# Even and odd tokens in separate tiles, dilated attention scores within a tile, and a different use of the held weight buffer

## The edit

Tile 0 now holds the even tokens and tile 1 the odd ones, so partition n of tile t is token 2n + t. Groups 1 and 2 look back by multiples of 4 and 16, so their queries meet keys of their own tile only: each of the two tiles has scores with 256 keys in group 0, and with 128 in groups 1 and 2. A head has six score products as before, of 2 x 256 and 4 x 128 columns in place of 3 x 256 and 3 x 128. Group 0 uses one half of TensorE's rows and groups 1 and 2 the other (group 1 had shared the half of group 0). A row of the softmax has 512 elements in either tile, where it had 768 and 384. There are eight transposes for a head in place of nine. The value products are the same in number, with 4 x 256 and 8 x 128 columns for a pair of heads in place of 6 x 256 and 6 x 128. The convolution and the scan run over time, so their input is put back in order as it leaves PSUM (a stride of two), and the scan's result is read in that stride, in two operations. Masks, the input and the output are laid out to match.

The order in which expert buffers are filled at first stays, but not the doubles they get: the held buffer takes double 3 (`HELD`), and double 0 lies in a ring buffer. A later double waits for the earlier one of its buffer, so double 9 waits for double 0, 10 for 1 and 11 for 2, where they waited for 1, 2 and 3; from 12 on nothing changes.

```diff
 DOUBLES = NE * 3
-SLOT_USES = [len(range(1 + j, DOUBLES, RING)) for j in range(RING)] + [1]
+HELD = 3
+
+
+def slot_of(d):
+    return d if d < HELD else ONCE if d == HELD else (d - 1) % RING
+
+
+SLOT_USES = [sum(slot_of(d) == j for d in range(DOUBLES)) for j in range(RING + 1)]
 M_UNITS = NE * 6
...
+        halves = [wide[:, 2 * j:2 * j + 2, :].rearrange("p s n -> p (s n)") for j in range(3)]
+        ring = [raws[:, 2:4, :].rearrange("p s n -> p (s n)"), halves[0], s03[:, 24:24 + 2 * UCOL], halves[1], halves[2]]
         ring += [raws[:, 4:6, :].rearrange("p s n -> p (s n)"), vat[:, D:D + 2 * UCOL],
                  raws[:, 0:2, :].rearrange("p s n -> p (s n)"), lru_full32[:, :]]
...
             def load_double(flow, d, row):
-                j = (d - 1) % RING if d else ONCE
+                j = slot_of(d)
                 eng.dma_start(ring[j], experts[ds(row + d, 1), :, :].rearrange("o p n -> (o p) n")
                               ).then_inc(flow.unit_in[j], 16)
 
...
             def load_rest(flow, before, row, first):
 
                 for d in range(first, DOUBLES):
-                    if d:
-                        eng.wait_ge(flow.unit_used, before + 2 * (d + 1))
+                    if d != HELD:
+                        earlier = d - RING if d - RING > HELD else d - RING - 1
+                        eng.wait_ge(flow.unit_used, before + (AHEAD + 2 * (earlier + 1)))
                     load_double(flow, d, row)
...
                         load_first(l, 6)
                     if u == 41:
                         eng.wait_ge(w_used, l * W_UNITS + (38 + SLOTS))
-                        load_first(l, 0)
+                        load_first(l, HELD)
                 eng.wait_ge(pv_done, l * 4 + 4)
                 load_first(l, 7)
-                for u, j in ((W_UNITS - 3, 1), (W_UNITS - 1, 8)):
+                for u, j in ((W_UNITS - 3, 0), (W_UNITS - 1, 8)):
                     eng.wait_ge(low_ready, l * W_UNITS + (u + 1 + SLOTS))
                     load_first(l, j)
                 for u in range(W_UNITS - SLOTS, W_UNITS):
                     eng.wait_ge(w_used, l * W_UNITS + (u + 1 + SLOTS))
-                    load_first(l, 3 + u % SLOTS)
+                    load_first(l, (1, 4, 5)[u % SLOTS])
                 eng.wait_ge(h2_low, l * 4 + 4)
                 load_first(l, 2)
...
-                            nc.scalar.activation(upad[:, c0:c0 + 4, 3:3 + S],
-                                                 pair[b][:, :].rearrange("p (c n) -> p c n", c=4), ACT.Copy
-                                                 ).then_inc(u_ready, 1)
+                            nc.scalar.activation(in_time(upad[:, c0:c0 + 4, 3:3 + S]), by_tile(pair[b][:, :]),
+                                                 ACT.Copy).then_inc(u_ready, 1)
                             for c in range(4):
-                                ins = nc.scalar.activation(conv[:, c0 + c, :], pair[b][:, c * S:(c + 1) * S],
+                                ins = nc.scalar.activation(conv[:, c0 + c, :].rearrange("p (n t) -> p t n", t=NT),
+                                                           pair[b][:, c * S:(c + 1) * S].rearrange(
+                                                               "p (t n) -> p t n", t=NT),
                                                            ACT.Identity,
                                                            scale=cur[:, C_CW + 24 + c0 + c:C_CW + 25 + c0 + c],
                                                            bias=cur[:, C_CB + c0 + c:C_CB + c0 + c + 1])
...
-                                pr = probs[:, 0:768] if t == 1 else probs[:, 768:1152]
...
+                                pr = probs[:, 512 * (1 - t):512 * (2 - t)]
...
-                            nc.scalar.activation(pT[:, h % 2, :], pS[:, 0:1152], ACT.Copy).then_inc(pT_ready, 1)
+                            nc.scalar.activation(pT[:, h % 2, :], pS[:, 0:1024], ACT.Copy).then_inc(pT_ready, 1)
...
                             for t in (1, 0):
-                                w = S if t else P
-                                cols = slice(0, 768) if t else slice(768, 1152)
-                                sc = slice(0, S) if t else slice(S, S + P)
-                                pr = probs[:, cols]
+                                pr = probs[:, 512 * (1 - t):512 * (2 - t)]
                                 chain.link(nc.vector.scalar_tensor_tensor(
-                                    pr.rearrange("p (g n) -> p g n", g=GROUPS),
-                                    pS[:, :].rearrange("p (g n) -> p g n", g=GROUPS)[:, :, sc], HD ** -0.5,
-                                    mask[:, :, S - w:S], ALU.mult, ALU.add))
+                                    pr.rearrange("p (b n) -> p b n", b=2),
+                                    pS[:, 0:1024].rearrange("p (b n) -> p b n", b=2)[:, :, t * S:(t + 1) * S],
+                                    HD ** -0.5, mask[:, t, :, :], ALU.mult, ALU.add))
                                 nc.vector.tensor_reduce(nmax[:, t:t + 1], pr, AX.X, ALU.max, negate=True
                                                         ).then_inc(max_ready, 1)
                             for t in (1, 0):
-                                pr = probs[:, 0:768] if t else probs[:, 768:1152]
+                                pr = probs[:, 512 * (1 - t):512 * (2 - t)]
...
-                            nc.vector.scalar_tensor_tensor(s2[:, cols], s0[:, cols], 0.5, rec[:, cols],
-                                                           ALU.mult, ALU.mult).then_inc(lru_full, 1)
+                            for t in range(NT):
+                                mixed, gate = (by_tile(a[:, cols])[:, :, t, :] for a in (s2, s0))
+                                ins = nc.vector.scalar_tensor_tensor(
+                                    mixed, gate, 0.5, in_time(rec[:, cols].rearrange("p (c n) -> p c n", c=4))[:, :, t, :],
+                                    ALU.mult, ALU.mult)
+                            ins.then_inc(lru_full, 1)
...
-                    turn, slot = divmod(6 * i + j - 1, RING) if i or j else (0, ONCE)
+                    d = 6 * i + j
+                    slot = slot_of(d)
+                    turn = sum(slot_of(e) == slot for e in range(d))
                     eng.wait_ge(flow.unit_in[slot], (n * SLOT_USES[slot] + (turn + 1)) * 16)
...
-                        for t, g in ((1, 0), (1, 2), (1, 1), (0, 2), (0, 0), (0, 1)):
-                            c = 4 * g + head // 2
-                            row = ((head + g // 2) % 2) * HD
-                            hp = slice(row, row + HD)
-                            col, w = (g * 512, S) if t else (g * 512 + S, P)
-                            ins = mm(pS[:, col:col + w], qT[hp, c, t * P:(t + 1) * P], kT[hp, c, 0:w],
-                                     start=True, stop=True)
+                        for t in (1, 0):
+                            for g in range(GROUPS):
+                                c = 4 * g + head // 2
+                                row = ((head + (g > 0)) % 2) * HD
+                                hp = slice(row, row + HD)
+                                tile = slice(t * P, (t + 1) * P)
+                                if g:
+                                    col, w, keys = 512 + t * S + (g - 1) * P, P, tile
+                                else:
+                                    col, w, keys = t * S, S, slice(0, S)
+                                ins = mm(pS[:, col:col + w], qT[hp, c, tile], kT[hp, c, keys],
+                                         start=True, stop=True)
                         ins.then_inc(qk_done, 1)
...
-                            for blk in range(9):
-                                g, part = (blk // 2, 1 + blk % 2) if blk < 6 else (blk - 6, 0)
-                                ins = nc.tensor.transpose(pS[:, (3 * g + part) * P:(3 * g + part + 1) * P],
+                            for blk in range(8):
+                                t, part = 1 - blk // 4, blk % 4
+                                ins = nc.tensor.transpose(pS[:, (2 * part + t) * P:(2 * part + t + 1) * P],
                                                           probs[:, blk * P:(blk + 1) * P], ident[:, :])
                             ins.then_inc(pT_done, 1)
 
...
                                 eng.wait_ge(aT_low, l * 4 + c)
-                            for kb in range(2):
-                                for g in range(GROUPS):
-                                    for a in range(2):
-                                        h = 2 * c + a
-                                        ins = mm(pO[a * HD:(a + 1) * HD, kb * P:S],
-                                                 v[:, kb, g * 512 + h * HD:g * 512 + (h + 1) * HD],
-                                                 pT[:, a, (3 * g + 2 * kb) * P:(3 * g + 2 + kb) * P],
-                                                 start=kb == 0 and g == 0, stop=kb == 1 and g == GROUPS - 1)
```

(65 more changed lines are left out.)

## The computation

```python
DILATED_GROUPS = ((128, 1), (512, 4), (2048, 16))     # (window, dilation), 8 heads of 64 each
h = rmsnorm(x, norm1)
q, k, v, u, g_lru, merge_logits = jnp.split(h @ w_in, cuts, axis=-1)
q, k = apply_rope(q, cos, sin), apply_rope(k, cos, sin)
for gi, (window, dilation) in enumerate(DILATED_GROUPS):
    # query t attends to keys t - j*dilation, j = 0..window//dilation
    o, lse = dilated_window_attention(q[:, :, gi], k[:, :, gi], v[:, :, gi], window, dilation)
alpha = jax.nn.softmax(jnp.stack(lses, axis=0), axis=0)       # over the three groups
attn = jnp.einsum('gbsh,gbshe->bshe', alpha, jnp.stack(outs, axis=0))
u_conv = sum(u_pad[:, j:j + S] * conv_w[j] for j in range(4)) + conv_b    # causal, over time
rec = rg_lru(u_conv, lru_wa, lru_ba, lru_wx, lru_bx, lru_lambda)          # a scan over time
lru_out = jax.nn.gelu(g_lru) * rec
gates = jax.nn.sigmoid(merge_logits + b_merge).reshape(B, S, 2, D_MODEL)
x = x + (gates[:, :, 0] * (attn @ w_proj_attn) + gates[:, :, 1] * (lru_out @ w_proj_lru)) @ w_out
h2 = rmsnorm(x, norm2)
x = x + moe_ffn(h2, ...)     # 16 SwiGLU experts (1024 -> 512 -> 1024), two of them for each token
```

## Where the time went without the edit

| what | before |
|---|---|
| median of 3 runs | 1067.06 us |
| the profiled execution, its own time | 1067.03 us |
| its span in the profile | 1064.9 us |
| PE busy | 1039.1 us, 98% of the span |
| DVE busy | 521.9 us, 49% |
| ACT busy | 399.5 us, 38% |
| read from HBM | 299.34 MB |
| mean granted TensorE clock | 0.996 of full speed |

### Its profile

The page is one execution under the profiler, slowest core; times in us unless marked ns, Lnnn a source line. Parts: engine busy times, 40 slices in busy tenths (PEclk is TensorE's granted clock), DMA queues, the critical chain, the costliest instruction groups (busy, mean ns, idle before and its releaser), DMA issues.

```text
span 1064.9 us, 14225 instructions
## 1 busy us (share of the span) xinstructions
PE 1039.1 (98%) x6092; PEld 725.9 (68%) x6092; DVE 521.9 (49%) x735; ACT 399.5 (38%) x532; POOL 8.0 (1%) x24
## 2 busy tenths in 40 slices
PE   7999999999999999999999999999999999999996
PEld 7988889999883434343398888999998734343432
DVE  6859857756751111111187697587566511111112
ACT  5675446654421111111175744475543211111112
POOL 0000000000000000000000000000000000000000
PEclk9999999999999999999999999999999999999999
DMA  9444544345978999999955355333478899999994
GB/s 352 169 150 163 192 161 157 118 152 206 375 316 320 427 429 425 430 426 428 390 200 193 123 195 200 128 116 154 159 259 364 325 376 426 428 427 426 430 427 178
DMA packets 28871, 301.41 MB, mean 283 GB/s; under 512 B 3200, under 2 KB 3840, under 8 KB 4992
## 3 DMA queue, kind: packets, MB, share of 16 engines
q1 hardware_dynamic: 28080, 296.73, 69.5%
q10 hardware_dynamic: 720, 3.67, 0.9%
HBM read 299.34 MB, written 1.05 MB: 282 GB/s over the span
## 4 chain that ended last, share of the span: by engine, by line
PE 87%; DMA 6%; DVE 3%; issue 1%; ACT 1%; SPq 0%; DVEq 0%; POOL 0%; ACTq 0%; POOLq 0%
PE pS L1250 27%; PE pair L1129 8%; PE pair L1131 8%; PE pair L1130 8%; PE pair L1166 7%; PE pair L1167 7%; PE pair L1168 7%; DMA vat<-experts 3%; DMA wide<-experts 3%; PE pair L1178 2%; PE pS L1339 2%; PE pO L1189 2%; PE pS L1352 1%; PE pO L1426 1%; PE pO L1409 1%
## 5 line engine op out<-in xcount | busy, mean ns | idle before, releaser
L686 DVE TENSOR_TENSOR split<-raws,split 128x2048 fp32r<-128x2048 f32 x86 | 196.6, 2290 | 109.7 <-ACT split L372 109.6
L372 ACT ACTIVATE split<-raws 128x2048 fp32r<-128x2048 f32 x86 | 164.6, 1917 | 34.0 <-PE pair L1168 15.7
L1129 PE MATMUL pair<-split,act_h 128*128 128x512 f32 x352 | 141.0, 401 | 0.5 <-DVE act_l L969 0.5
L1166 PE MATMUL pair<-act_h,split 128*128 128x256 f32 x480 | 138.1, 288 | 0.0
L1131 PE MATMUL pair<-split,act_l 128*128 128x512 f32 x352 | 137.3, 390 | 0.0
L1130 PE MATMUL pair<-split,act_h 128*128 128x512 f32 x352 | 137.2, 390 | 0.0
L1167 PE MATMUL pair<-act_l,split 128*128 128x256 f32 x480 | 135.7, 283 | 0.0
L1168 PE MATMUL pair<-act_h,split 128*128 128x256 f32 x480 | 135.7, 283 | 0.0
L1250 PE MATMUL pS<-wide,s 128*64 128x512 f32 x576 | 128.9, 595 | 4.9 <-DMA wide<-experts 3.6
L1250 PE MATMUL pS<-raws,s 128*64 128x512 f32 x544 | 121.8, 595 | 0.0
L1250 PEld LDWEIGHTS pS<-wide,s 128*64 128x64 f32 x576 | 39.6, 137 | 81.5 <-issue 71.1
(11 more groups left out here) (224 smaller groups left out, 1417.2 us busy)
## 6 DMA issues: line engine op xcount, KB each, us to landing
raws<-stream SPq DMA_DIRECT2D x88, 1024.0 KB, 4.8
wide<-experts SPq DMA_DIRECT2D x36, 2048.0 KB, 18.7
raws<-experts SPq DMA_DIRECT2D x34, 2048.0 KB, 17.7
vat<-experts SPq DMA_DIRECT2D x12, 2048.0 KB, 20.0
s<-experts SPq DMA_DIRECT2D x12, 2048.0 KB, 17.1
lru_full<-experts SPq DMA_DIRECT2D x2, 2048.0 KB, 8.2
vat<-blockdiag ACTq DMA_DIRECT2D x2, 1024.0 KB, 8.0
vat<-norm_rows ACTq DMA_DIRECT2D x3, 512.0 KB, 8.9
```

Of the source, the lines that this page charges most:

```text
L372: nc.scalar.activation(high[:, s, :], raws[:, s, :], ACT.Copy).then_inc(high_ready, 1)
L686: nc.vector.tensor_tensor(low[:, s, :], raws[:, s, :], high[:, s, :].bitcast(f32), ALU.subtract).then_inc(low_ready, 1)
L1129: mm(outs[t], xh(k0 + k, t), high[:, slot, w], start=start and k == 0, stop=False)
L1166: mm(o, high[:, slot, w], xh[:, k, :], start=k == 0, stop=False)
```

## A guess before measuring

TensorE was taken to bound the kernel before the experts, and TensorE's products and the weight stream, close together, in the expert stage. Attention 6.3 us plus experts 3.5 us made 9.8 us off 1067.1: 1057.3 us, between 1052.8 and 1061.8.

## Measured

Faster: a run takes 1.1% less time than it did.

The kernel after takes 1056.41 us (median of 4 runs, 1053.45 to 1056.98), and the kernel before took 1067.09 us beside it: a ratio of 0.9893, 95% interval 0.9881 to 0.9904, or 10.7 us less. The forecast was 1057.3 us, between 1052.8 and 1061.8.

A forecast was written before the change was run, and what follows sets the result against it.

The forecast's parts named there:

- TensorE sets the pace up to the experts: Before the experts: TensorE is busy almost without a gap, so attention's saving, 6.3 us together, comes off the end at once.
- VectorE and ScalarE hold nothing up there: Attention: VectorE and ScalarE also get less softmax work, but do not hold anything up; no saving counted.
- Transposes and value products by columns: Attention: nine transposes to eight save 1.7 us; value products from 2304 to 2048 columns save 1.9 us.
- The scores by columns: Attention scores: 1152 moving columns to 1024 save 1/9, 0.17 us in each of 16 heads, 2.7 us.
- products to issue in order: Attention scores: in-order issue mostly prevents the 0.5 us a head that full overlap of the row halves would save.
- The experts: Expert stage: first refill released 3.5 us earlier; nearly all 3.6 us of weight waits go, about 3.5 us over two layers.
- The risk that was named: Experts: TensorE waits a whole transfer, 4.9 us, for the second double in each layer: 1070.6 us; chance of slower 0.03.

## Afterwards

### Why the time came out close to the forecast, and where the steps were off

**TensorE sets the pace up to the experts.** The prediction took every microsecond saved there to come off the end. With the attention change alone, and the expert buffers used as before, the kernel took 1058.34 us in place of 1067.58, 9.2 us less; TensorE's groups in attention got shorter by 16 x 0.41 for the scores, 16 x 0.11 for the transposes and 8 x 0.21 for the value products, 10.0 us. This is the main cause of the measured 10.7 us, and the greater part of it is the scores, whose two row halves now have equal work. About 0.6 us were given back to small waits on the other engines: TensorE now waits 0.4 us for ScalarE's copy of the transposed probabilities, which it never did before, and 1.4 in place of 1.2 us for VectorE's low part of the attention output. The prediction had VectorE and ScalarE hold nothing up there. Now the chain of waits runs through these two from 174 to 206 us, where before it stayed on TensorE; they hardly hold TensorE up yet, but little slack is left.

**Transposes and value products by columns.** They were taken in proportion, 1.7 and 1.9 us. The transposes measured 0.87 in place of 0.98 us (1.8 us in all), the value products 1.89 in place of 2.10 us (1.7 us). That held.

**The scores by columns: this step failed.** The prediction took 1152 columns to 1024, 1/9 of 1.50 us, 2.7 us in all, and expected products to issue in order, so that the two halves of TensorE's rows would mostly not overlap. They measured 1.09 us, 6.6 us in all. A head's scores use 64 rows, and the two halves work side by side: the time is that of the longer half (512 columns 1.09 us, 768 columns 1.50 us, 1024 columns 1.95 us). Before, groups 0 and 1 shared a half (768 columns), and now group 0 has one half and groups 1 and 2 the other (512 columns each). With all six products in one half, and no other difference, the scores took 1.95 us a head and the kernel 1069.74 us, slower than before the whole change. With the halves kept but the products of one half all put ahead of those of the other, the scores took 1.10 us and the kernel 1055.89 us: the order in the program did not hold a half back. So the scores are two thirds of what TensorE's groups in attention saved (6.6 of 10.0 us), and they owe it to the balance of the halves: with the new columns but group 1 still beside group 0, the longer half would have 512 + 256 = 768 columns, as before (worked out, not run). The trace of the kernel before already showed the overlap. In its first 0.1 us of scores two products run, both of 256 columns and both recorded from 149.1 us on, the first of either half in the source:

```profile
...
L1339 PE MATMUL pS<-raws x2: 480/480/480, 149.1 to 149.1; 64*128 64x256 f32 x2
...
```

The Trainium skill, in "TensorEngine Tiling (Array Packing)", section "Theoretical Speedup", gives up to 2x for products with 64 rows or fewer; this case agrees, 1.95 us against 1.09 us, 1.8x. In "TensorE: Matmul & The Clock Gate", section "The mechanism", it says that matmuls start and end strictly in the order of the program. By that rule the run with the halves put apart should have lost most of the overlap, 0.4 us a head or more (an estimate from the 1.95 us with all in one half); it lost none, and a product of the second half is recorded as starting together with the first of the other. The measurement decides here, for products in different row halves.

**The experts: the right mechanism, and half of the size.** The prediction counted the first refill 3.5 us earlier, which the trace shows (it is issued 3.7 us after the first expert product in place of 7.1), and expected nearly all of the 3.6 us of waits for late weights to go, 3.5 us of time. What it left out is that the held buffer's double frees nothing wherever it stands: moved from double 0 to double 3, it leaves a later stretch of 9.3 us without an issue, and a hole at 338 to 342 us, 217 GB/s. By the bytes that the stream moved, about 2.1 of the 3.4 us that it had gained in layer 0 were lost there again, and 1.9 of 2.7 us in layer 1 (estimates). The waits went from 3.6 to 2.3 us, the experts of layer 0 gained 1.6 us and those of layer 1 nothing. The buffer change alone brought 2.2 us (1065.38 against 1067.58), and behind the attention change about 1.5 us are left for it (10.7 less 9.2). With the held buffer at double 4 the later hole closed, TensorE no longer waited for a transfer in the profiled execution, and the kernel took 1054.57 us. How much of that is the hole stays open: the timed runs overlap with those of double 3, and the profiled execution of the buffer change alone had the later hole and waited 0.3 us only.

**The risk that was named.** The second double now lies in a buffer that comes free late; TensorE was expected to wait for it in the unlikely case. It never waits there: the first stretch of expert products takes 7.09 us, as before.

The forecast of 1057.3 us thus rests on two errors that nearly cancel: attention was taken at 6.3 us and gave about 9.1, the experts were taken at 3.5 us and gave 1.5 in the profile. That it came so close is in part luck.

### What to carry to other kernels

Where products use half of TensorE's rows, count the columns of each half and compare the longer ones, not the sums. By this reading, leaving out columns in the shorter half brings nothing (not run here). Where a buffer in a stream of transfers is not refilled, its use is a missing release: find how many transfers are queued at that time, and put it where the queue is long enough to last over it. Three queued transfers of 2.1 MB did not last over a gap of 9.3 us between issues, and four nearly did.

### What was not expected of the hardware

Products of the two row halves ran side by side in both orders of the source that were run: 1.10 us a head with the halves in two blocks, 1.09 us in turn, 1.95 us with all of them in one half. In the trace a product of 128 columns is recorded from the same 150.4 us on as one of 256 columns that stands four instructions ahead of it in the source. Whether this reaches over longer programs than these twelve instructions wasn't tried.
